# A diffusion backbone on eight cores: where two bias tables are exponentiated, how attention A's units leave PSUM, and when the second norm's second half comes

## The chip, the cores and the metric

The program runs on all eight cores of one Trainium2 chip, with no exchange between them. Cores 0 to 3 each take one latent sequence of 1024 tokens, cores 4 to 7 each take four prompts of 256 tokens. All eight run the same instructions on different data. The metric is the device time of the slowest core in microseconds (us); the number given for a kernel is the median of its runs.

Names of engines: PE is TensorE, ACT is ScalarE, DVE is VectorE, POOL is GpSimd, SP is SyncE.

## The reference

Four layers are computed; each has three attention branches and an MLP. Shown is the part that the change concerns.

```python
def layer(x, l):
    h = rmsnorm(x, g_norm1[l]) * (1 + m[1]) + m[0]            # first norm
    qa, ka, va, qb, kb, vb, qc, kc, vc, gates = project(h)
    # A: differential attention, 4 heads of 128 values, two score maps a head
    o = softmax(q1 k1^T) v - lam * softmax(q2 k2^T) v
    oa = rmsnorm(o, g_subln) * (1 - lam_init)
    ob = gqa_attention(qb, kb, vb)                            # B: grouped queries
    # C: neighbourhood attention, a learned relative bias on the latent keys
    p = softmax(concat([q k^T * scale + bias, q k_ctx^T * scale]))
    oc = p @ concat([v, v_ctx])
    y = sum(gates[i] * (o_i @ w_branch[i]) for i in "abc")
    x = x + m[2] * (y @ w_out[l])
    h2 = rmsnorm(x, g_norm2[l]) * (1 + m[4]) + m[3]           # second norm
    x = x + m[5] * (square(relu(h2 @ w_ff1[l])) @ w_ff2[l])   # MLP
```

C's bias enters as a factor: exp(s + bias) = exp(s) * exp(bias). For each layer and each of four tiles of two heads the kernel holds a table of exp(bias), 128 x 2304 values in bf16, and multiplies it into the exponentials of the scores.

## The kernel before

Activations lie with features on the partitions: xT holds the residual stream in float32, hT the normed and modulated input in bf16, 8 tiles of 128 features by two halves of 512 tokens. Weights pass through a ring of four slots of 1 MB (wring), filled by POOL's DMAs in an order written out ahead of time (weight_blocks).

A layer is a row of stages: the head (A's projections), the stream (all three attentions), the merge (gates and branch projections), the output projection O, and the MLP's two halves F (64 groups of 8 matmuls with 512 columns) and E (16 groups of 32).

**The stream** has 212 steps: 80 for A, 80 for B, 52 for C. In a step PE computes scores of two heads (L736) into one of two pairs of PSUM banks, ACT takes their exponential (act_exp: L1059, L1062) into a ring of six buffers (pring), and PE multiplies them with the values three steps later (L777), into banks 4 to 6. Scores of step n wait for the exponential of step n-2. Between these, PE does pieces of other work that a plan puts at fixed steps (fill_plan): projections of B and C (L837, L848), rotations (L815), square sums, and blocks of the modulation of the later stages. Every ten steps of A are one unit: a tile of Q and a half of the queries.

**A unit of A is read out** by DVE (dve_unit_read) once its values are summed. A head's 128 sums and the softmax's denominator lie side by side in PSUM, 129 columns a block, three blocks in banks 4 and 5 each and one of each map in bank 6. Two reciprocals of the denominators (L1321, L1322), a block of the modulation if one is due (L1224), two multiplications out of PSUM into raw (L1326, L1329), then the difference of the maps (L1333). The second multiplication signals RAW, and PE's first values of the next unit wait for it.

**The four bias tables.** Tables 0 and 1 lie in the buffer nf, table 2 in the arena, table 3 in rf; the last 512 columns of table 1 lie in the arena too (the edge table). POOL loads each from HBM (pool_bias) behind the modulation's weight blocks 5, 6 and 7 (TABLE_BEHIND), in the first steps of the stream, as nf also holds the norms' intermediate (dve_xnorm, L1241, read by act_affine, L993) until then. ACT exponentiates each in place (act_table, L1069, L1070) behind steps 22, 42, 62 and 130 (TABLE_AT). DVE multiplies them in from step 162 on (dve_bias). In the merge nf holds the running sum.

**The second norm** lies over the end of O and the start of F. The squares of each feature tile are summed by POOL (L1613), one matmul with ones adds over the partitions (pe_added_sum, L641), ACT makes the reciprocal root (act_rstd: Ln L981, Exp L984), DVE multiplies (dve_xnorm) and ACT applies scale and shift (act_affine). The second half's sum stands behind F's group 1 on PE; F's groups 0 to 7 use the first half, group 8 is the first that needs the second.

All engines run their instructions in the order written; a wait holds everything behind it on its engine.

## Time and profile before

| | us |
|---|---|
| runs | 2847.51, 2848.92, 2852.72 |
| median | 2848.92 |
| the profiled execution, whole | 2849.25 |
| its span, core 0 (the slowest) | 2848.2 |
| spans of cores 1 to 7 | 2826.9, 2823.7, 2846.5, 2835.1, 2845.0, 2837.4, 2847.6 |
| PE busy | 2697.5 (95%) |
| ACT busy | 1550.9 (54%) |
| DVE busy | 1345.1 (47%) |
| POOL busy | 292.6 (10%) |

Busy time is an average over stages with different limits, so it tells little by itself. The page's chain of work that ended last has PE with 80% of the span, DMA and ACT with 5% each and DVE with 4%. A wait names the engine that stood idle and what released it.

### The profile page before, as it was taken

Reading aid. Unit: us, or ns where it says so; the run is one execution under the profiler, and the core shown is the slowest. Engines: PE = TensorE matmul, PEld = TensorE weight load, DVE = VectorE, ACT = ScalarE, POOL = GpSimd, SP = SyncE. Lnnn points to the kernel's source line nnn. Section 1 sums busy time; section 2 is a strip of 40 time slices with the busy share of each in tenths; the row PEclk is TensorE's granted clock in tenths of the full one; section 3 lists DMA queues with packets and bytes.
Section 4 is the critical chain, followed back from the end, with each engine's and each line's share of the span. In section 5 each row is a group of like instructions: output and inputs, shape, how many; then the busy total and the mean of one; then the engine's idle time right before and its main releaser. Section 6 shows DMA issues by size and latency. Waiting matters only on the chain.

```text
span 2848.2 us, 57267 instructions; the slowest of 8 cores (2823.7 to 2848.2 us)
## 1 busy us (share of the span) xinstructions
PE 2697.5 (95%) x20592; PEld 1346.8 (47%) x20592; DVE 1345.1 (47%) x2282; ACT 1550.9 (54%) x1972; POOL 292.6 (10%) x404
## 2 busy tenths in 40 slices
PE   4899999999989999999998999999999899999998
PEld 1455544444445554444445555444444555444443
DVE  2665544541456464453165636454216664545412
ACT  4699842530469983252058997244216899525311
POOL 1100000201110000110211000020021000002011
PEclk9999999999999999999999999999999999999999
DMA  9665354444475544434438444444435741444442
GB/s 197 144 114 99 67 92 87 77 74 75 93 141 92 99 84 80 83 74 75 79 96 150 78 89 95 74 85 80 81 62 119 133 78 50 77 81 75 89 75 74
DMA packets 80109, 261.13 MB, mean 92 GB/s; under 512 B 21472, under 2 KB 31328, under 8 KB 60896
## 3 DMA queue, kind: packets, MB, share of 16 engines
q0 software_dynamic: 52864, 214.52, 43.2%
q1 hardware_dynamic: 26976, 42.94, 4.1%
q8 instruction: 179, 2.93, 0.4%
q14 instruction: 90, 0.74, 0.1%
HBM read 424.75 MB, written 41.94 MB: 164 GB/s over the span
## 4 chain that ended last, share of the span: by engine, by line
PE 80%; DMA 5%; ACT 5%; DVE 4%; issue 4%; POOL 1%; DVEq 0%; ACTq 0%; POOLq 0%; SPq 0%
PE psall L936 16%; PE psall L923 15%; PE psall L868 11%; PE psall L777 7%; PE psall L736 7%; PE psall L879 6%; PE psall L837 5%; DMA nf<-rbx 4%; PE psall L907 3%; PE psall L673 3%; PE psall L848 2%; ACT pring L1062 2%; ACT pring L1059 2%; PE psall L622 1%; DMA identb<-ident 1%
## 5 line engine op out<-in xcount | busy, mean ns | idle before, releaser
L1062 ACT ACTIVATE pring<-psall,sm_s 128x1024 bf16<-128x1024 f32 x464 | 503.4, 1121 | 49.8 <-PE psall L736 41.9
L923 PE MATMUL psall<-hT_s,wring 128*128 128x512 bf16 x2048 | 444.6, 379 | 4.6 <-ACT hT_s L993 4.6
L936 PE MATMUL psall<-arena,wring 128*128 128x512 bf16 x2048 | 443.3, 379 | 0.0
L777 PE MATMUL psall<-arena,pring 128*128 128x65 bf16 (+1 forms) x6784 | 406.6, 205 | 19.0 <-DVE pring L1290 5.8
L777 PEld LDWEIGHTS psall<-arena,pring 128*128 128x128 bf16 x6784 | 345.7, 98 | 158.3 <-issue 71.1
L1059 ACT ACTIVATE pring<-psall 128x1024 bf16<-128x1024 f32 x384 | 391.9, 1025 | 36.4 <-PE psall L736 31.0
L736 PE MATMUL psall<-arena 64*128 64x256 bf16 (+2 forms) x2688 | 336.6, 306 | 52.1 <-ACT pring L1062 36.6
L868 PE MATMUL psall<-hT_s,wring 128*128 128x512 bf16 x1536 | 364.9, 379 | 0.0
L1132 ACT ACTIVATE rf<-psall,sm_s 128x512 f32<-128x512 f32 x192 | 132.0, 687 | 354.8 <-PE psall L868 354.7
L976 ACT ACTIVATE sqb<-xT_s 128x512 bf16<-128x512 f32 x144 | 88.6, 626 | 427.8 <-DVE xT_s L1478 420.4
L923 PEld LDWEIGHTS psall<-hT_s,wring 128*128 128x128 bf16 x2048 | 200.3, 98 | 246.9 <-issue 7.5
L936 PEld LDWEIGHTS psall<-arena,wring 128*128 128x128 bf16 x2048 | 200.4, 98 | 241.6
L1493 DVE TENSOR_TENSOR arena<-rf 128x512 bf16<-128x512 f32 x256 | 178.9, 699 | 245.8 <-ACT rf L1150 245.8
L1150 ACT ACTIVATE rf<-psall 128x512 f32<-128x512 f32 x256 | 152.5, 596 | 259.2 <-PE psall L923 254.4
L1478 DVE SCALAR_TENSOR_TENSOR xT_s<-psall,mT,xT_s 128x512 f32<-128x512 f32 x128 | 95.6, 749 | 392.7 <-PE psall L936 352.2
L837 PE MATMUL psall<-hT_s,wring 128*128 128x512 bf16 x832 | 254.5, 388 | 4.3 <-DVE arena L1408 3.1
L868 PEld LDWEIGHTS psall<-hT_s,wring 128*128 128x128 bf16 x1536 | 148.6, 98 | 177.6 <-issue 1.5
L879 PE MATMUL psall<-arena,wring 128*128 128x512 bf16 x768 | 197.1, 379 | 0.0
L736 PEld LDWEIGHTS psall<-arena 64*128 64x128 bf16 x2688 | 99.1, 94 | 159.0 <-issue 110.4
L1462 DVE TENSOR_TENSOR raw<-psall,rf 128x512 f32<-128x512 f32 x128 | 88.5, 691 | 150.1 <-PE psall L879 147.5
L673 PE MATMUL psall<-hT_s,wring 128*128 128x512 bf16 x512 | 121.7, 389 | 7.4 <-DMA identb<-ident 5.5
L993 ACT ACTIVATE hT_s<-nf,mT,modA 128x512 bf16<-128x512 f32 x128 | 96.1, 805 | 43.6 <-DVE nf L1241 42.1
(126 smaller groups left out, 2379.1 us busy)
## 6 DMA issues: line engine op xcount, KB each, us to landing
wring<-w_ff POOLq DMA_DIRECT2D x64, 1024.0 KB, 8.7
wring<-w_mod POOLq DMA_DIRECT2D x48, 1024.0 KB, 11.6
wring<-w_gb POOLq DMA_DIRECT2D x48, 768.0 KB, 8.0
wring<-w_qkv POOLq DMA_DIRECT2D x28, 1024.0 KB, 9.0
nv<-stage SPq DMA_DIRECT2D x72, 256.0 KB, 2.3
nkT<-stage SPq DMA_DIRECT2D x72, 256.0 KB, 2.4
wring<-w_o POOLq DMA_DIRECT2D x8, 1024.0 KB, 9.3
xT_s<-xT POOLq DMA_DIRECT2D x4, 1024.0 KB, 19.1
```

The lines of the kernel that those rows point to most:

```text
L673: mm = pe.matmul(bank(name), wv[:, k, j * 128:(j + 1) * 128], hT[:, k, h * 512:(h + 1) * 512], start=k == 0, stop=k == 7)
L736: mm = pe.matmul(ps[:, 2 * (i % 2) + x, o:o + n], KT(mix, st.j, kt * 128, (kt + 1) * 128)[p, :], QT(mix, st.j, st.qp * 512 + q0, st.qp * 5 ...
L777: mm = pe.matmul(value_sums(mix, x, c % 4), pring[:, i % NP, x, e:e + 128], V_and_one(mix, kt, st.j, x), start=st.first and opens, stop=st ...
L837: mm = pe.matmul(out, wv[:, k, j * 128:(j + 1) * 128], hT[:, k, h * 512:(h + 1) * 512], start=k == 0, stop=k == 7)
L868: i = pe.matmul(bank(("G", l, c, h, br)), gv[:, k, c % 2 * 128:(c % 2 + 1) * 128], hT[:, k, h * 512:(h + 1) * 512], start=k == 0, stop=k == 7)
L879: i = pe.matmul(bank(("B", l, c, h, br)), bv[:, k, c % 2 * 128:(c % 2 + 1) * 128], OT(br * 4 + k, h * 512, (h + 1) * 512), start=k == 0, s ...
L923: mm = pe.matmul(bank(("F", l, j, h)), wv[:, k, j % 4 * 128:(j % 4 + 1) * 128], hT[:, k, h * 512:(h + 1) * 512], start=k == 0, stop=k == 7)
L936: mm = pe.matmul(bank(("E", l, c, h)), wv[:, j, :], arena[:, j * 1024 + h * 512:j * 1024 + (h + 1) * 512], start=j == 0, stop=j == 31)
L1059: act.activation(out=pring[:, i % NP, :, :], in_=ps[:, 2 * (i % 2):2 * (i % 2) + 2, :], func=AF.Exp, scale=0.125).then_inc(EXP.sem, EXP.do ...
L1062: act.activation(out=pring[:, i % NP, :, :], in_=ps[:, 2 * (i % 2):2 * (i % 2) + 2, :], func=AF.Exp, bias=smc("mb", st.col), scale=0.125). ...
L1150: act.activation(out=rf[:, n % 4, :], in_=bank(("F", l, j, h)), func=AF.Relu).then_inc(EVA.sem, EVA.done(("F", l, j, h)))
L1493: dve.tensor_tensor(out=arena[:, j * 1024 + h * 512:j * 1024 + (h + 1) * 512], in0=rf[:, n % 4, :], in1=rf[:, n % 4, :], op=ALU.mult).then ...
```

## The change

Three things are moved or rewritten, and the buffers that they need.

1. Tables 0 and 1 of layers 1 to 3 are loaded and exponentiated in the MLP of the layer in front: loaded behind weight blocks 1 and 4 of F, exponentiated on ACT behind F's groups 24 and 40. For that the norms' intermediate leaves nf for the first four buffers of pring, read as float32 (normed). Tables 2 and the edge part, now with a semaphore of its own, are loaded behind modulation block 6 and exponentiated behind steps 85 and 95; table 3 stays at 130. In layer 0 tables 0 and 1 are loaded behind blocks 7 and 8 and exponentiated behind steps 55 and 75.
2. A unit of A is copied out of PSUM as it is, denominators and all, in two copies; RAW is signalled behind the second. Reciprocal and one multiplication then work on the copy, in place.
3. The second half's sum stands behind F's group 2 in place of 1, and what follows it on ACT and DVE comes a group later too.

In order of the file: the tables of numbers, the buffers, pe_ffn, act_ffn, dve_unit_read, gpsimd_program.

```diff
-TABLE_BEHIND = (5, 6, 7)
-TABLE_AT = {22: 0, 42: 1, 62: 2, 130: 3}
+TABLE_IN_MLP = (24, 40)
+TABLE_AT = {85: (2,), 95: ("edge",), 130: (3,)}
+TABLE_AT_FIRST = {55: (0,), 75: (1,), 85: (2,), 95: ("edge",), 130: (3,)}
...
-        raw = sb("raw", [128, 2, 512], F32)
+        raw = sb("raw", [128, 2, 516], F32)
...
+        def normed(k):
+            t = pring[:, :, :, :].rearrange("p a x b -> p (a x b)")[:, k % 4 * 1024:(k % 4 + 1) * 1024]
+            return t.bitcast(F32)
...
-                if i == 1:
+                if i == 2:
                     pe_added_sum(pe, l, 1, HALVES, 1)
...
-                if n == 1:
+                if n == 2:
                     act_rstd(act, l, 1, 1)
-                if 2 <= n < 6:
-                    act_affine(act, l, 1, 2 * n - 4, 1)
-                    act_affine(act, l, 1, 2 * n - 3, 1)
+                if 3 <= n < 7:
+                    act_affine(act, l, 1, 2 * n - 6, 1)
+                    act_affine(act, l, 1, 2 * n - 5, 1)
+                if n in TABLE_IN_MLP and l + 1 < DEPTH:
+                    act_table(act, l + 1, TABLE_IN_MLP.index(n))
...
-            dve.reciprocal(part_view(rr[:, p, :], ((4, 2), (1, 3))), psum_view(4, 128, ((512, 2), (129, 3))))
-            dve.reciprocal(part_view(rr[:, p, 3:8], ((4, 2),)), psum_view(6, 128, ((129, 2),))).then_inc(
-                AND.sem, AND.done(("r", l, mix, g)))
+            dve.tensor_copy(out=raw[:, :, 0:387], in_=psum_view(4, 0, ((512, 2), (1, 387))))
             dve_unit_mod(dve, l, mix, g)
-            dve.wait_ge(AND.sem, AND.at("r", l, mix, g))
-            dve.tensor_tensor(out=part_view(raw[:, 0, :], ((512, 2), (128, 3), (1, 128))),
-                              in0=psum_view(4, 0, ((512, 2), (129, 3), (1, 128))),
-                              in1=part_view(rr[:, p, :], ((4, 2), (1, 3), (0, 128))), op=ALU.mult)
-            dve.tensor_tensor(out=raw[:, :, 384:512], in0=psum_view(6, 0, ((129, 2), (1, 128))),
-                              in1=part_view(rr[:, p, 3:8], ((4, 2), (0, 128))), op=ALU.mult).then_inc(
+            dve.tensor_copy(out=raw[:, :, 387:516], in_=psum_view(6, 0, ((129, 2), (1, 129)))).then_inc(
                 RAW.sem, RAW.done((l, mix, g)))
             dve.wait_ge(RAW.sem, RAW.at(l, mix, g))
...
+            dve.tensor_tensor(out=sums, in0=sums, in1=part_view(rr[:, p, :], ((4, 2), (1, 4), (0, 128))),
+                              op=ALU.mult).then_inc(AND.sem, AND.done(("n", l, mix, g)))
...
-                if b[0] == "mod" and b[2] in TABLE_BEHIND:
-                    pool_bias(pool, l, b[2] - TABLE_BEHIND[0])
+                if b[0] == "mod" and b[2] == 6 or b[0] == "mod" and l == 0 and b[2] in (7, 8):
+                    pool_bias(pool, l, {6: 2, 7: 0, 8: 1}[b[2]])
+                if b[0] == "f" and b[2] in (1, 4) and l + 1 < DEPTH:
+                    pool_bias(pool, l + 1, (1, 4).index(b[2]))
```

**The order on ACT, layer 0's MLP.** L1150 is F's Relu, L981 and L984 the reciprocal root of the second half, L993 its scale and shift. Before:

```order
L1150 ACTIVATE rf<-psall 128x512 x2
L981 ACTIVATE rs<-psall,epsc 128x512
L984 ACTIVATE rs<-rs 128x512
L1150 ACTIVATE rf<-psall 128x512
L993 ACTIVATE hT_s<-nf,mT,modA 128x512 x2
...
L1150 ACTIVATE rf<-psall 128x512 x58
```

and now (the same are L1159, L988, L991, L1000; L1079 is a table):

```order
L1159 ACTIVATE rf<-psall 128x512 x3
L988 ACTIVATE rs<-psall,epsc 128x512
L991 ACTIVATE rs<-rs 128x512
L1159 ACTIVATE rf<-psall 128x512
L1000 ACTIVATE hT_s<-pring,mT,modA 128x512 x2
...
L1159 ACTIVATE rf<-psall 128x512 x18
L1079 ACTIVATE nf<-nf 128x2304
L1159 ACTIVATE rf<-psall 128x512 x16
L1079 ACTIVATE nf<-nf 128x1792
L1159 ACTIVATE rf<-psall 128x512 x23
```

The reciprocal root stands one Relu later, the norm's intermediate is read from pring, and two tables of layer 1 stand among the Relus.

**The order on POOL, the first steps of layer 1's stream.** The rows with rbx load tables. Before:

```order
L1561 DMA wring<-w_mod 128x4096
L1599 DMA nf<-rbx 128x2304
L1561 DMA wring<-w_mod 128x4096
L1596 DMA arena<-rbx 128x512
L1597 DMA nf<-rbx 128x1792
L1561 DMA wring<-w_mod 128x4096
L1599 DMA arena<-rbx 128x2304
L1561 DMA wring<-w_mod 128x4096 x3
```

and now:

```order
L1577 DMA wring<-w_mod 128x4096 x2
L1612 DMA arena<-rbx 128x2304
L1614 DMA arena<-rbx 128x512
L1577 DMA wring<-w_mod 128x4096 x4
L1577 DMA wring<-w_qkv 128x4096
```

The two transfers into nf are gone from here, and table 2's comes one modulation block earlier, with the edge part. They stand now in layer 0's MLP, behind the second and the fifth block of w_ff:

```order
L1577 DMA wring<-w_ff 128x4096 x2
L1612 DMA nf<-rbx 128x2304
L1628 TENSOR_TENSOR raw<-sqb 128x512
L1628 TENSOR_TENSOR raw<-raw,sqb 128x512 x5
...
L1577 DMA wring<-w_ff 128x4096
L1628 TENSOR_TENSOR sqb<-raw,sqb 128x512
L1577 DMA wring<-w_ff 128x4096
L1612 DMA nf<-rbx 128x1792
L1577 DMA wring<-w_ff 128x4096 x8
```

**The order on DVE, a unit of A read out in layer 0**, before:

```order
L1321 RECIPROCAL rr<-psall 128x2x3
L1322 RECIPROCAL rr<-psall 128x2
L1326 TENSOR_TENSOR raw<-psall,rr 128x2x384
L1329 TENSOR_TENSOR raw<-psall,rr 128x2x128
L1333 SCALAR_TENSOR_TENSOR rs<-raw,neglam 128x512
```

and now:

```order
L1334 COPY raw<-psall 128x2x387
L1336 COPY raw<-psall 128x2x129
L1339 RECIPROCAL rr<-raw 128x8
L1344 TENSOR_TENSOR raw<-raw,rr 128x8x128
L1348 SCALAR_TENSOR_TENSOR rs<-raw,neglam 128x512
```

PSUM is read by the first two rows alone; the multiplication has 8 x 128 elements in one instruction.

## Rows read from the trace of the kernel before

**Rows 1.** Waits of core 0, whole span (engine line <- releaser: us in total, times, longest).

```profile
ACT nf L1070 <- DMA nf<-rbx: 22.1, 4, 6.0
PE psall L736 <- ACT pring L1062: 36.6, 30, 6.7
PE psall L641 <- POOL sqb L1613: 9.0, 5, 3.1
PE psall L777 <- DVE raw L1329: 5.6, 21, 0.8
```

**Rows 2.** Stretches of layer 1 (window, length, busy per engine, PEclk, DMA share, GB/s).

```profile
820.73:842.10 21.37, 13.98 (x155) 8.09 (x154) 9.62 (x20) 13.92 (x16) 2.64 (x5) 0.87 1.02 172
870.84:883.49 12.65, 12.18 (x155) 7.51 (x153) 9.19 (x19) 11.82 (x16) 0.53 (x1) 1.00 0.42 76
883.49:897.32 13.83, 12.65 (x156) 7.74 (x155) 9.20 (x19) 13.66 (x16) 0.53 (x1) 1.00 0.47 87
897.32:910.04 12.72, 12.18 (x155) 7.48 (x153) 9.30 (x20) 11.81 (x17) 0.53 (x1) 1.00 0.42 75
910.04:923.21 13.17, 11.95 (x155) 7.19 (x154) 9.10 (x19) 11.91 (x16) 0.53 (x1) 1.00 0.45 83
923.21:935.50 12.29, 11.40 (x131) 6.08 (x130) 8.85 (x17) 11.80 (x15) 0.00 (x0) 1.00 0.10 31
935.50:946.71 11.21, 10.75 (x157) 6.32 (x156) 6.72 (x13) 11.11 (x13) 4.71 (x8) 1.00 0.74 112
969.17:981.54 12.37, 11.04 (x132) 5.96 (x130) 4.87 (x9) 12.14 (x12) 0.53 (x1) 1.00 0.45 90
```

**Rows 3.** The same view, steps 15 to 85 of layers 0 to 3; layer 3's 65 to 85.

```profile
124.70:224.77 100.07, 87.75 (x1079) 53.20 (x1078) 64.71 (x135) 88.88 (x109) 5.84 (x11) 0.97 0.68 119
820.73:923.21 102.48, 90.04 (x1079) 54.30 (x1078) 64.79 (x135) 89.11 (x110) 5.82 (x11) 0.95 0.68 119
1515.76:1615.94 100.18, 88.99 (x1079) 53.74 (x1078) 64.77 (x135) 89.00 (x109) 5.84 (x11) 0.97 0.68 119
2209.02:2308.63 99.61, 87.62 (x1015) 52.38 (x1014) 64.57 (x132) 88.89 (x109) 4.78 (x9) 0.97 0.57 102
2283.50:2308.63 25.13, 23.11 (x245) 13.27 (x243) 18.26 (x36) 23.62 (x31) 0.00 (x0) 1.00 0.02 4
```

**Rows 4.** Timeline of layer 1 at step 22 (start, length, instruction [idle before <- releaser]).

```profile
838.07 2.12 ACT L1070 ACTIVATE nf<-nf 128x2304 bf16<-128x2304 bf16 x1 [5.76 <-DMA nf<-rbx]
```

**Rows 5.** Transfers into nf, issue to landing.

```profile
DMA to landing us min/median/max: 22.9/25.5/27.7
```

**Rows 6.** Timeline of one unit of A read out, layer 1, units 4 and 5.

```profile
880.16 0.20 DVE L1321 RECIPROCAL rr<-psall 128x6 f32<-128x6 f32 x1 [0.58 <-PE psall L777]
880.51 0.96 DVE L1326 TENSOR_TENSOR raw<-psall,rr 128x768 f32<-128x768 f32 x1
881.38 0.41 DVE L1329 TENSOR_TENSOR raw<-psall,rr 128x256 f32<-128x256 f32 x1
881.94 1.07 PE L777 MATMUL psall<-arena,pring 128*128 128x129 bf16 x16 [0.17 <-DVE raw L1329]
883.98 0.69 DVE L1372 COPY rf<-psall 128x512 f32<-128x512 f32 x1 [1.32 <-PE psall L837]
884.78 0.49 DVE L1374 TENSOR_SCALAR tmpb<-rf,sm_s 128x512 bf16<-128x512 f32 x1
885.47 0.39 PE L815 MATMUL psall<-tmpb,permb 128*128 128x512 bf16 x1
```

**Rows 7.** Timeline of layer 1's MLP, its first groups.

```profile
1228.51 1.17 POOL L1613 TENSOR_TENSOR sqb<-raw,sqb 128x512 bf16<-128x512 f32 x1
1229.82 0.38 PE L641 MATMUL psall<-sqb,ones 128*128 128x512 bf16 x1 [1.47 <-POOL sqb L1613]
1230.04 20.23 PE L923 MATMUL psall<-hT_s,wring 128*128 128x512 bf16 x93
1238.34 1.51 ACT L993 ACTIVATE hT_s<-nf,mT,modA 128x512 bf16<-128x512 f32 x2
```

60 lines of the change are left out of this document (36 added, 24 removed).

## The prediction

> **What bounds the kernel now.** I read the page's busy shares first: PE 95%, everything else near half. So only what makes PE stand idle, or run slowly, can be won. Next the list of waits: it shows which idle time of PE another engine ends, and in [rows 1] the reader is to see one wait of ACT on a transfer, four times, 22.1 us together and up to 6.0 us each, and behind it PE waiting for ACT's exponentials (36.6 us in 30 waits, the longest 6.7). Then the timeline at that place [rows 4]: ACT reaches table 0's exponential behind step 22 and stands 5.76 us, since the table has not landed; a transfer into nf takes 22.9 to 27.7 us from issue to landing [rows 5]. The queue there is full: the DMA share of the stretch is 1.02 [rows 2]. PE, two steps ahead at most, runs dry.
>
> Then stretches of ten steps, one unit of A each, which cost the same work every time. In [rows 2] a stretch without a table takes 12.65 to 13.17 us, with a table 13.83, and the one in which ACT waits for the transfer 21.37, at a granted clock of 0.87: part of it PE ran at 1.2 GHz in place of 2.4, after its idle time. ACT is busy 11.8 of 12.65 us and PE 12.18, so A is close to both engines' limit and a table's exponential has little room in it. The MLP is another matter: its one wait of over a microsecond on PE is that before the second norm's sum [rows 7].
>
> The profiled execution took 2849.25 us whole, 0.33 more than the median 2848.92; I work against the former and take 0.3 off at the end.
>
> **Tables leave A's steps.** Before, steps 15 to 85 take 100.07, 102.48, 100.18 and 99.61 us in layers 0 to 3 [rows 3]. Clean, they are five stretches of 12.65, one of 12.72 and one of 13.17 [rows 2], 89.1 us together; in layer 3, where less of the modulation is left, the last two are 25.13 [rows 3], so 5 x 12.65 + 25.13 = 88.4. That gives 102.48 - 89.1 = 13.4 in layer 1, 100.18 - 89.1 = 11.1 in layer 2, 99.61 - 88.4 = 11.2 in layer 3. This takes the wait, the slow clock behind it and the three exponentials together, as the stretches hold them all. Layer 0 keeps two tables in A, later: table 0 at 55 costs 13.83 - 12.65 = 1.2, table 1 at 75 falls into a stretch with 1.26 us of ACT idle (13.17 against 11.91), so I take 0.4 for it. No transfer is waited for: the table rides behind block 7 at the latest some 20 steps ahead. 100.07 - 89.1 - 1.6 = 9.4. Sum: 45.1. From below, the transfers that stay in the queue (table 2, the edge part) may still delay something there: 40. From above, layers 0 and 2 may have stretches as short as layer 3's: 48.
>
> **Table 2 and the edge part enter B, all four layers.** In A the table adds 13.66 - 11.82 = 1.84 us to ACT's busy time of a stretch, and the stretch is then ACT's busy time and 0.17 more (the stretch from 883.49 [rows 2]). At 85 the stretch has 11.80 of ACT in 12.29: with 1.84 it is 13.64 + 0.17 = 13.81, 1.5 longer. At 95 it has 11.11 in 11.21, so the edge part (512 columns, estimated by the slope from a table at 0.5 us) counts in full: 0.5. Together 2.0 a layer, 8.0 in all. Bounds: table 3 at 130, the nearest row in B, makes its stretch 12.37 against 11.21 of the one at 95, so 1.2 with the edge part hidden, 4.8 in all; 2.8 with both durations in full, 11.2 in all. I take 8.0, as ACT is the fuller engine at 85 and 95.
>
> **Tables 0 and 1 in the MLP.** Behind groups 24 and 40 ACT is held some 2 us (2.12 for the larger one [rows 4]). A group lasts 1.74 us (93 matmuls in 20.23 [rows 7]) and four banks stand between PE and ACT's Relu, so PE would have to be held 3 groups, 5 us. Cost nothing; if that cover were gone it would be 2 us each, 12 in all. No other function set is needed: the root's Ln and Exp already stand among the Relus in the order of ACT. On POOL each transfer is issued behind a weight block; the weights behind it have a ring of three blocks, 24 groups or 42 us, ahead, and a transfer into nf takes at most 27.7 even in a full queue [rows 5]. Nothing.
>
> **A unit read out.** From the first reciprocal (880.16) to the end of the second multiplication (881.79) is 1.63 us; PE's first values wait 0.17 of it [rows 6], 5.6 us over 21 waits [rows 1]. Two PSUM operations of 768 and 256 elements take 0.96 and 0.41, which is 1.07 ns an element. The copies have 774 and 258, so 0.97 and 0.41, started at once, overlapping 0.09 as the two multiplications do, with the modulation's 0.1 between: RAW at 1.38, 0.25 earlier. A wait shrinks by the smaller of itself and 0.25: I take 3.0 of the 5.6. What is late next is DVE itself: reciprocal (0.2), a multiplication of 1024 elements (0.41 + 768 x 1.07 = 1.23) and three handovers of 0.1 put the difference 1.4 us later than now. Behind it is 1.32 us of idle time before L1372, and 0.20 between the end of L1374 (885.27) and the rotation (885.47) that needs it [rows 6]. With PE 0.17 earlier, 1.32 + 0.20 - 0.17 = 1.35 against 1.4: covered, and nothing to spare. Bounds: 5.6 won, or, with a multiplication 0.4 us dearer, 0.3 lost in each of some 28 units, 9 in all.
>
> **The second norm's sum.** PE waits 1.47 us a layer for POOL's last addition, which ends at 1229.68 [rows 7]. Group 2 would run from 1228.35 to 1230.09 in that time, so the sum behind it waits no more: 1.47 won. Late next: the last scale and shift, which now ends at 1239.85. The sum's matmul moves from 1229.82 to 1230.09, and Ln now has group 2's Relu ahead of it, which stood behind the root before: 0.3 to 0.6 later, I take 0.5: 1240.35. Group 8 starts at 1230.3 + 5 x 1.74 = 1239.0, and needs the eighth tile with its last matmul at 1240.5. No wait, or 0.1. 1.4 x 4 = 5.5; from below 3 if the chain slips by half a us more, from above 5.9.
>
> **Sum.** 45.1 - 8.0 + 3.0 + 5.5 = 45.6. 2849.25 - 45.6 = 2803.65, less 0.3: 2803. The slowest core is the one I read; cores 1 and 2, with shorter waits at step 22, end some 20 us earlier and gain less, so the cores draw together and none of them takes over the lead by this. A core may still meet a stretch at 1.2 GHz of its own, a few us.
>
> **Rivals.** (1) *DVE becomes late in A.* The difference comes so late that the rotation, and through it the stretch, waits. For it: 1.35 us of room against 1.4. Against it: the DVE rows on float32 all keep to 1.07 ns an element. It gives 2803 + 3 lost + 9 = 2815. The Trainium skill (VectorE: DVE Perf Modes, Rules for kernel authors) says on matmul output to accept one element a cycle, or to copy it to SBUF first if many operations follow, and to keep the number of chained operations low; here one multiplication follows, which by that rule is a pass too many, and this rival is what it would look like.
> (2) *The tables cost in B what they cost in full, and the queue still holds something up*: 11.2 in place of 8.0, 40 in place of 45.1: 2803 + 3 + 5 = 2811. For it: DMA share near 1 in the first 35 steps with the modulation's weights alone. Against: no wait of PE on those weights in the stream.
> (3) *Slower: the MLP's weights come late.* Six table transfers stand in the queue in front of F's weights. The blocks have 42 us from issue to use, so each table would have to stretch that past 42 before PE waits at all, and past 42 + 7.6 before six of them eat the gain of 45.6; at 54 us each it is 6 x 12 = 72 lost against 45.6 won, 2875. [rows 5] shows 27.7 at most with a full queue, and the MLP's queue is not full.
> (4) *More is won*, as the clock falls less elsewhere too and the upper ends come, 48 in A and 5.6 at the units: 2797.
>
> **Chances.** The forecast 0.66, with a range of its own from 2798 to 2809; (1) 0.12; (2) 0.14; (3) 0.02; (4) 0.06. Runs of this kernel tell a change from none at about 0.2%, 5.7 us. Every case but (3) is beyond that on the faster side; for several small losses adding up to no change I keep 0.02 out of the others. So faster 0.96, same 0.02, slower 0.02. The range reaches from (4) into (1): 2795 to 2815.
>
> **What would show it.** Right: no wait of ACT on a transfer into nf; stretches of A all between 12.4 and 13.3 us in layers 1 to 3; the stretches from 85 and 95 at about 13.8 and 11.7; no wait of PE before the added sum of the second half; Relus with a table among them and PE unbroken at groups 24 to 45. Wrong: the rotation L815 or ACT's square waiting for DVE in A (rival 1); PE waiting on w_ff (rival 3); a wait of PE on the second half's h at group 8 above 0.5 us; a table in layer 0 that still waits for its transfer.

## The result

The changed kernel takes 2822.16 us (median of 4 runs, 2819.42 to 2825.43). In the runs taken beside it before takes 2850.7, and the ratio is 0.9898 with a 95% interval of 0.9886 to 0.991: faster by 1.0%. Predicted were 2803 us, with a range of 2795 to 2815. The direction was right, the size was not: of the 45.6 us that the sum promised, the two profiled executions show 26.8 (2849.25 to 2822.47), and the time lies outside the range. In some executions the cores of one die ran at a lower granted clock and took longer; the ratios leave those out, and as the kernel before did not take the same time in every set of runs, kernels of different sets are compared by their ratios.

Three of the eight cores after, by the view of the cores: core 0, which the prediction read, the fastest and the slowest (before the spans were 2823.7 to 2848.2, 2838.8 on their mean):

```profile
core 0: 2817.6 us, clock 0.994
...
core 2: 2807.5 us, clock 0.994
...
core 4: 2821.4 us, clock 0.993
```

The slowest core is now core 4, and the mean over the eight is 2813.9: 24.9 less than before on the mean, 26.8 on the slowest. All views of the changed kernel below are of core 4. Its page, busy shares and two of the DMA queues:

```profile
PE 2689.0 (95%) x20592; PEld 1344.7 (48%) x20592; DVE 1380.6 (49%) x2282; ACT 1549.4 (55%) x1972; POOL 292.3 (10%) x404
...
q0 software_dynamic: 52864, 214.52, 43.9%
...
q8 instruction: 179, 2.93, 0.4%
```

DVE has 35 us more work than before (1345.1), the second pass over each unit. The last line has not been used so far; it explains something below.

**The waits** (engine, line <- releaser: us in total, times, longest). No wait of ACT on a transfer into nf is left ([rows 1] had 22.1 us), the wait for POOL's sum is left only at the very end, and PE stands 23.0 us for exponentials where it stood 43.6: the 36.6 for L1062 (now L1069) are 5.6, but the 7.0 for L1059 (now L1066) have grown to 17.4. ACT's wait for the unit's sum of squares has grown from 3.8 us to 10.5, and PE's for the rows that the rotation needs from 0.2 to 1.5. The last two rows are PE standing for nothing that the trace names, 15.0 us; one of the experiments is about them:

```profile
PE psall L743 <- ACT pring L1066: 17.4, 15, 2.0
PE psall L743 <- ACT pring L1069: 5.6, 20, 0.4
PE psall L648 <- POOL sqb L1628: 3.1, 1, 3.1
ACT ss L1087 <- DVE ss L1354: 10.5, 26, 0.5
PE psall L822 <- DVE tmpb L1390: 1.5, 5, 0.5
PE psall L784 <- issue: 7.8, 9, 2.1
PE psall L743 <- issue: 7.2, 17, 2.3
```

and two rows of the kernel before, to be read beside them and [rows 1]:

```profile
PE psall L736 <- ACT pring L1059: 7.0, 9, 1.5
ACT ss L1078 <- DVE ss L1338: 3.8, 20, 0.5
```

**Stretches of ten steps in layer 1** (window: length, busy time of PE, PEld, DVE, ACT, POOL, PEclk, DMA share, GB/s), from steps 15, 45, 65, 75, 85, 95 and 125. They answer to [rows 2]:

```profile
815.23:829.41 14.18, 12.47 (x155) 7.57 (x154) 10.41 (x20) 12.00 (x15) 2.13 (x4) 1.00 1.06 169
855.60:868.26 12.66, 12.27 (x155) 7.65 (x154) 10.31 (x19) 11.79 (x16) 0.53 (x1) 1.00 0.49 87
881.36:894.29 12.93, 12.40 (x155) 7.64 (x154) 10.48 (x20) 11.79 (x15) 0.53 (x1) 1.00 0.45 83
894.29:907.30 13.01, 12.00 (x156) 7.25 (x154) 10.23 (x20) 12.01 (x16) 0.53 (x1) 1.00 0.40 73
907.30:922.09 14.79, 12.63 (x132) 6.43 (x131) 9.49 (x18) 14.03 (x17) 0.00 (x0) 0.88 0.23 55
922.09:933.53 11.44, 10.81 (x157) 6.31 (x156) 6.82 (x13) 11.40 (x14) 4.71 (x8) 1.00 0.77 112
955.99:968.36 12.37, 11.05 (x131) 5.96 (x130) 4.87 (x9) 12.13 (x11) 0.53 (x1) 1.00 0.34 72
```

The 21.37 us of step 15 are down to 14.18. The stretch with table 2 takes 14.79, not the 13.81 of the working, and its clock is 0.88. The edge part costs 0.23 (11.44 against 11.21).

**Steps 15 to 85 of layers 0 to 3**, and layer 0's stretches with table 0 and table 1; they answer to [rows 3]:

```profile
122.49:219.55 97.06, 88.45 (x1079) 54.03 (x1078) 72.69 (x135) 86.68 (x107) 6.45 (x12) 0.96 0.70 120
815.23:907.30 92.07, 86.20 (x1080) 53.00 (x1078) 72.58 (x136) 83.18 (x106) 5.30 (x10) 1.00 0.68 117
1502.07:1592.24 90.17, 86.11 (x1079) 52.81 (x1078) 72.64 (x135) 82.92 (x105) 5.39 (x10) 1.00 0.68 118
2190.97:2280.64 89.67, 84.44 (x1015) 51.35 (x1014) 72.31 (x132) 83.01 (x105) 4.33 (x8) 1.00 0.58 101
176.83:192.39 15.56, 13.56 (x156) 8.31 (x154) 10.30 (x19) 14.06 (x17) 0.53 (x1) 0.89 0.42 71
205.33:219.55 14.22, 12.00 (x155) 7.21 (x154) 10.26 (x19) 13.37 (x16) 0.53 (x1) 1.00 0.41 74
```

Together 369.0 us against 402.4 before: 33.4 won, where the working had 45.1 for the tables and 3.0 for the units.

**A unit read out** (timeline of layer 1: start, length, instruction), one unit. It answers to [rows 6]:

```profile
865.20 0.96 DVE L1334 COPY raw<-psall 128x774 f32<-128x774 f32 x1 [0.47 <-PE psall L784]
866.15 0.42 DVE L1336 COPY raw<-psall 128x258 f32<-128x258 f32 x1
866.98 1.23 DVE L1344 TENSOR_TENSOR raw<-raw,rr 128x1024 f32<-128x1024 f32 x1
868.31 0.75 DVE L1348 SCALAR_TENSOR_TENSOR rs<-raw,neglam 128x512 f32<-128x512 f32 x1
868.98 0.69 DVE L1388 COPY rf<-psall 128x512 f32<-128x512 f32 x1
869.77 0.49 DVE L1390 TENSOR_SCALAR tmpb<-rf,sm_s 128x512 bf16<-128x512 f32 x1
870.40 0.38 PE L822 MATMUL psall<-tmpb,permb 128*128 128x512 bf16 x1
871.43 0.68 DVE L1354 TENSOR_REDUCE ss<-rs 128x4 f32<-128x512 f32 x1
872.21 0.30 ACT L1087 ACTIVATE ss<-ss,epsl 128x4 f32<-128x4 f32 x1 [0.40 <-DVE ss L1354]
```

Before, L1372 (now L1388) had 1.32 us of idle time ahead of it. Now it follows the difference at once, at 868.98, and the rotation comes 0.14 after the row that it needs.

**Table 2** in the stretch from 85 (timeline of layer 1, ACT and PE):

```profile
908.31 2.11 ACT L1079 ACTIVATE arena<-arena 128x2304 bf16<-128x2304 bf16 x1
912.00 0.40 PE L743 MATMUL psall<-arena 64*128 64x256 bf16 x4 [2.00 <-ACT pring L1066]
```

PE stands 2.00 us for the exponential that is queued behind the table, and from 912.30 the clock is at half (1.2 GHz) for 3.41 us.

**The second norm's sum** (timeline of layer 1's MLP), to be read beside [rows 7]:

```profile
1216.83 1.17 POOL L1628 TENSOR_TENSOR sqb<-raw,sqb 128x512 bf16<-128x512 f32 x1
1218.23 0.38 PE L648 MATMUL psall<-sqb,ones 128*128 128x512 bf16 x1
1218.45 21.83 PE L930 MATMUL psall<-hT_s,wring 128*128 128x512 bf16 x100
```

The sum waits for nobody any more, and behind it PE runs on unbroken, past group 8.

### The profile page after: what moved, and what is told of

The parts are those of the page before. It is cut to its first block, busy times and chain, and to the rows that moved or that the text cites. A ratio compares the mean times of both kernels' runs of the same rounds, so it can differ in the third digit from the quotient of the medians.

```text
span 2821.4 us, 57317 instructions; the slowest of 8 cores (2807.5 to 2821.4 us)
## 1 busy us (share of the span) xinstructions
PE 2689.0 (95%) x20592; PEld 1344.7 (48%) x20592; DVE 1380.6 (49%) x2282; ACT 1549.4 (55%) x1972; POOL 292.3 (10%) x404
## 3 DMA queue, kind: packets, MB, share of 16 engines
q8 instruction: 179, 2.93, 0.4%
## 4 chain that ended last, share of the span: by engine, by line
PE 85%; ACT 5%; issue 4%; DVE 4%; DMA 1%; POOL 0%; DVEq 0%; ACTq 0%; POOLq 0%; SPq 0%
PE psall L943 16%; PE psall L930 15%; PE psall L875 12%; PE psall L784 8%; PE psall L743 8%; PE psall L844 6%; PE psall L886 6%; PE psall L914 3%; PE psall L680 3%; PE psall L855 3%; ACT pring L1066 2%; ACT pring L1069 2%; PE psall L629 1%; PE psall L832 1%; DMA identb<-ident 1%
## 5 line engine op out<-in xcount | busy, mean ns | idle before, releaser
L1069 ACT ACTIVATE pring<-psall,sm_s 128x1024 bf16<-128x1024 f32 x464 | 503.1, 1119 | 53.9 <-PE psall L743 47.1
L1066 ACT ACTIVATE pring<-psall 128x1024 bf16<-128x1024 f32 x384 | 391.1, 1024 | 37.8 <-PE psall L743 33.0
L743 PE MATMUL psall<-arena 64*128 64x256 bf16 (+2 forms) x2688 | 335.3, 305 | 32.9 <-ACT pring L1066 17.4
L1159 ACT ACTIVATE rf<-psall 128x512 f32<-128x512 f32 x256 | 152.4, 595 | 247.0 <-PE psall L930 242.7
L1000 ACT ACTIVATE hT_s<-pring,mT,modA 128x512 bf16<-128x512 f32 x128 | 96.1, 805 | 44.5 <-DVE pring L1253 43.1
## 6 DMA issues: line engine op xcount, KB each, us to landing
wring<-w_mod POOLq DMA_DIRECT2D x48, 1024.0 KB, 13.8
```

Source lines behind the costliest of these rows:

```text
L743: mm = pe.matmul(ps[:, 2 * (i % 2) + x, o:o + n], KT(mix, st.j, kt * 128, (kt + 1) * 128)[p, :], QT(mix, st.j, st.qp * 512 + q0, st.qp * 5 ...
L1066: act.activation(out=pring[:, i % NP, :, :], in_=ps[:, 2 * (i % 2):2 * (i % 2) + 2, :], func=AF.Exp, scale=0.125).then_inc(EXP.sem, EXP.do ...
L1069: act.activation(out=pring[:, i % NP, :, :], in_=ps[:, 2 * (i % 2):2 * (i % 2) + 2, :], func=AF.Exp, bias=smc("mb", st.col), scale=0.125). ...
L1159: act.activation(out=rf[:, n % 4, :], in_=bank(("F", l, j, h)), func=AF.Relu).then_inc(EVA.sem, EVA.done(("F", l, j, h)))
```

## The experiments

Where the text speaks of the mean of the cores, it is the mean over the eight cores of the profiled execution: a core's own bad luck is 7 us and more in either kernel, and the mean is steadier. The mean moves too: between two profiles of the changed kernel by 3.0 us over the whole span, nearly all of it in the head (0.9) and in steps 15 to 85 (1.7), and by 0.1 at most in steps 0 to 15 and 85 to 105.

**One part alone, the norm (e1).** Before, with these edits and their like on ACT and DVE:

```diff
-                if i == 1:
+                if i == 2:
                     pe_added_sum(pe, l, 1, HALVES, 1)
```

> The kernel before with the second norm's second half a group later and nothing else. The prediction's term was 5.5 us won (bounds 3 to 5.9); in the profile of the changed kernel the four F stages are 6.1 us shorter in sum. If the term is that edit's own, this run is 5.5 to 6 us faster than before (2845), and PE has no wait before the added sum of the second half. The rival: the F stages were shortened by something else too (the tables gone from the start of the next stream, POOL's queue in another order); then this run wins clearly less, 3 us or under.

Measured: ratio 0.998 (0.9971 to 0.9989), 5.7 us faster. The first half of the MLP takes 449.1 us over the four layers, 455.3 before and 449.2 in the changed kernel. The waits of this kernel still have the transfer, and POOL's sum only at the end:

```profile
ACT nf L1070 <- DMA nf<-rbx: 21.8, 4, 6.2
...
PE psall L641 <- POOL sqb L1613: 3.1, 1, 3.1
```

The term of 5.5 holds, and is that edit's own.

**One part alone, the copies (e2).** Before, with the change's read-out:

```diff
-            dve.reciprocal(...)
+            dve.tensor_copy(out=raw[:, :, 0:387], in_=psum_view(4, 0, ((512, 2), (1, 387))))
             dve_unit_mod(dve, l, mix, g)
-            dve.tensor_tensor(...)
+            dve.tensor_copy(out=raw[:, :, 387:516], in_=psum_view(6, 0, ((129, 2), (1, 129))))
...
```

> The kernel before with the units of A copied out of PSUM, then divided, and nothing else. Theory 1 (the gain and the loss cancel: RAW comes 0.25 us earlier, but the difference comes 1.37 us later and the rotation and the square sum now wait 0.10 and 0.13 us in each unit): within 2 us of before. The prediction's term: 3.0 us won. The rival, DVE late in A as the cause of the missing 17 us: 5 to 9 us slower than before.

Measured: ratio 1.0014 (0.9986 to 1.0042). The waits of this kernel's slowest core:

```profile
ACT ss L1078 <- DVE ss L1342: 8.3, 21, 0.5
...
PE psall L777 <- DVE raw L1324: 0.2, 1, 0.2
```

PE's wait for raw is gone as worked out, 5.6 us to 0.2. What it bought is seen by stretch, on the mean of the cores over four layers: steps 0 to 15 take 1.4 us less, steps 15 to 85 0.4 more, steps 85 to 105 1.1 more. In layer 1 the stretch from 45 gains (12.58 to 12.37), that from 55, with a table, loses (13.82 to 14.05). The stretch from 85 has no table in this kernel, and loses all the same (12.30 to 12.61). There the rows show what replaces the wait for raw: over steps 85 to 105 PE stands 2.0 us for DVE's part of the rotation (rf, L1367) and 0.3 for its input (tmpb, L1378), where before it stood 1.2 and nothing (four layers, mean of the six cores whose PE records are complete). So a gain at one place is given back at another, and by stage nothing is left over steps 0 to 105 (569.4 us against 569.3). DVE as the culprit for the missing 17 us is out; a gain of the size of the 3.0 lies within the interval, and is neither shown nor excluded by it.

**The changed kernel without the copies (e3).** The same edit taken back in the changed kernel.

> The changed kernel with the units read out as before (divide out of PSUM), tables and norm changed. Theory 1 (the copy is neutral by itself): within 2 us of the changed kernel, 2820 to 2824. The rival (DVE's longer chain holds the stretches, above all where a table is exponentiated in them): 2811 to 2815. The prediction's own step would make it 3 us slower than the changed kernel, 2825.

Measured: 2828.05 us, ratio 0.9904 (0.9889 to 0.9918), against the changed kernel's 0.9898. By stage it is 2.1 us longer over steps 0 to 105 than the changed kernel on the mean of the cores, and 4.0 longer than the second profile of that kernel (551.8, 549.7, 547.8). The rival (DVE's chain is what holds A) falls: without the chain nothing is won. It falls although the sign that the prediction gave for it is there, ACT's longer wait for the sum of squares and PE's at the rotation. The part that both pairs of kernels show is steps 0 to 15, 1.3 to 1.4 us shorter with the copies (80.0 to 78.6, 79.9 to 78.6); beyond it the changed kernel wins 0.8 to 2.7 us by them in its two profiles, no more than two profiles of one kernel differ by.

**The tables three steps earlier (e4).**

```diff
-TABLE_AT = {85: (2,), 95: ("edge",), 130: (3,)}
-TABLE_AT_FIRST = {55: (0,), 75: (1,), 85: (2,), 95: ("edge",), 130: (3,)}
+TABLE_AT = {82: (2,), 92: ("edge",), 130: (3,)}
+TABLE_AT_FIRST = {62: (0,), 72: (1,), 82: (2,), 92: ("edge",), 130: (3,)}
```

> The changed kernel with the tables in the stream three steps earlier in their stretch of ten: behind steps 82, 92 and 130 in layers 1 to 3, and behind 62, 72, 82, 92 and 130 in layer 0. Theory 2 (behind a step that ends in 5 ACT is full with the unit's square, roots and exponentials, so a table is paid whole and PE falls to 1.2 GHz behind it; behind one that ends in 2 it costs 1.2 us as at 42 and 62 before): the stretch with table 2 takes 13.3 to 13.8 us in place of 14.0 to 14.8, layer 0's with tables 0 and 1 some 3 us less together, 4 to 8 us faster than the changed kernel, 2814 to 2818. The rival (a table costs its own 1.8 us wherever it stands in A and B, and the slow clock comes of other things): same as the changed kernel within 2 us, 2820 to 2824.

Measured: 2816.54 us, ratio 0.9882 (0.9845 to 0.9919); on the mean of the cores 2807.8 against 2813.9, and steps 15 to 105 take 463.6 against 471.1. The stretches of layer 1 from 75 (table 2 behind 82), 85 (the edge part behind 92) and 95, in that kernel's slowest core, 5:

```profile
894.12:908.19 14.07, 12.22 (x156) 7.38 (x155) 10.97 (x20) 13.66 (x17) 0.53 (x1) 1.00 0.47 87
908.19:920.37 12.18, 11.30 (x132) 5.96 (x130) 8.85 (x17) 12.18 (x18) 0.00 (x0) 1.00 0.17 46
920.37:931.53 11.16, 10.71 (x157) 6.29 (x156) 6.81 (x13) 11.07 (x13) 4.72 (x8) 1.00 0.71 106
```

and the only wait of PE for the exponential behind the table there (timeline):

```profile
907.48 0.39 PE L743 MATMUL psall<-arena 64*128 64x512 bf16 x2 [0.84 <-ACT pring L1069]
```

In layers 1 and 2 the stretch from 75 takes 1.0 us more with table 2 (14.06 against 13.04), in layer 3, where it is shorter without one, 1.6 (13.96 against 12.38); the stretch with the edge part takes no more than without it, and the clock stays at 1.00. The expectation had 13.3 to 13.8 for the stretch, so the table is dearer than at 42 and 62 before. Over steps 75 to 105 of layers 1 to 3 the two instructions together cost 0.8 us a layer here and 2.2 in the changed kernel, against a kernel that has next to nothing of either (the tables in one column, below). So the position sets the price: the same instructions cost less than half three steps earlier. Behind a step that ends in 5, ACT has the unit's square, two roots and the tile's own functions to do in the next five steps; PE stands 2.00 us in one piece, and the 3.41 us behind it run at 1.2 GHz. Behind a 2 it stands 0.84. Why the same work of ACT delays PE less there is read from the order of the two timelines and was not tested by itself.

**Layer 0's loads later (e5).** On top of the last:

```diff
-                if b[0] == "mod" and b[2] == 6 or b[0] == "mod" and l == 0 and b[2] in (7, 8):
-                    pool_bias(pool, l, {6: 2, 7: 0, 8: 1}[b[2]])
+                if b[0] == "mod" and b[2] == 6 or b[0] == "mod" and l == 0 and b[2] in (9, 10):
+                    pool_bias(pool, l, {6: 2, 9: 0, 10: 1}[b[2]])
```

> The kernel with the stream's tables three steps earlier (e4), and layer 0's loads of tables 0 and 1 issued behind the modulation's blocks 9 and 10 in place of 7 and 8. In e4 the stretch from step 35 of layer 0 takes 15.6 us over the cores against 12.7 in layers 1 and 2, with PE standing 2.6 to 2.9 us at step 41 on four cores, on nothing that the trace shows. Theory 3 (the full DMA queue of 129 to 163 us, in which the two tables ride with the weights, is what PE stands for): that stretch falls to 13.2 or less on the mean of the cores, and the kernel is 2 to 3 us faster than e4, 2813 to 2815. The rival (the stall belongs to the place, whatever is in the queue): the stretch stays above 14.5 and the time at e4's 2816.5.

Measured: 2812.13 us, ratio 0.9873 (0.9848 to 0.9898). The stretch from 35 of layer 0 falls from 15.6 to 13.5 on the mean of the cores. But kernels that leave these loads where they were have 13.5 (the one without the copies), 13.8 (table 2 in the head, below), 14.5 and 14.4 (the changed kernel, twice) there. The place varies by 2 us between profiles of equal loads, so this run does not show that the later loads did it. Inconclusive.

**PE's instructions shifted (e6).** The stalls with "issue" as their releaser wait for nothing that the trace names. They stand at the same few steps on whichever cores have one. Ahead of the first modulation block:

```diff
+            if l == 0 and b == 0 and j0 == 0:
+                for _ in range(64):
+                    pe.matmul(ps[:, bk, col:col + 1], wv[:, 0, 0:128], cs[:, 0:1], start=True, stop=True)
```

> e4 with 64 more tiny matmuls (and their 64 weight loads) on PE ahead of the very first modulation block, where PE stands waiting for weights anyway; they are overwritten, the result is the same. PE's stalls on nothing that the trace shows stand at counts of PE's instructions that differ by whole multiples of 256 (7355, 7611, 7869; 12988; 19132; 24763; 30139). Theory 4 (PE's instructions arrive in pieces of a fixed number, and a piece is late when the queue is full): with 128 more ahead of them the stalls keep to the same counts from the program's start, so they come 128 instructions earlier in the work: none at steps 197 and 204 of layer 0 but one between them, near 200, none at step 21 of layer 1 but near 15 to 18. The rival (the stall is a property of the work at those steps, such as its operands or a bank): they stay at steps 41, 197, 204, 210 of layer 0, 21 and 206 of layer 1, 31 and 195 of layer 2. The time is that of e4 within 3 us.

Measured: 2816.72 us in the one run, as e4. Stalls over 0.6 us in layers 0 to 2 and the place of each, counted in PE's instructions (matmuls, weight loads and the waits of its sequencer) from the program's start, over the cores whose records are complete, with the layer and step of each below:

```
e4       2238  4539  7355  7611  7869  12988  19132  24763  30139
step     0/41 0/112 0/197 0/204 0/210   1/21  1/206   2/31  2/195
shifted  1979  7099  7355  7869 13756  16059  18875  19132  19388  24508  30395  30653
step     0/30 0/188 0/193 0/206  1/40  1/110  1/195  1/203  1/210   2/20  2/198  2/205
```

The counts of either kernel differ by whole multiples of 256, give or take 3, and the two share one grid (7355, 7869, 19132 stand in both). The steps are others: none is left at 0/41, 0/197, 1/21 or 2/31, and there are new ones at 0/30, 0/193, 1/40 and 2/20. The expectation's own places were not all met: nothing stands between steps 15 and 18 of layer 1, and the next one there is at 1/40, three multiples further on. So a stall falls on a grid of instruction counts and does not belong to the work; which points of the grid have one is another matter. The longest of the shifted kernel, on core 2 (timeline):

```profile
350.67 0.33 PE L787 MATMUL psall<-arena,pring 128*128 128x65 bf16 x3 [3.39 <-issue]
```

What arrives at that grid is in the page above: the queue named "instruction" moves 179 packets, 2.93 MB, so 16384 bytes each. Of all 648 stalls of PE over 0.6 us with "issue" as releaser, in the fourteen profiles of eight cores, each ends within 0.7 to 1.9 us after the end of one of these packets, 601 of them 1.2 to 1.7 us after it. For that 3.39 us: the packet started at 348.45, ended at 349.40, and PE went on at 350.67. 179 x 256 is 45,824, and PE executes 45,787 instructions, 41,184 matmuls and weight loads and 4,603 waits and the like. (The count of packets alone is not exact: the shifted kernel has 45,915 instructions and 179 packets too.) The Trainium skill (Perfetto Trace Analysis, The 4-stage abstract model) has instructions of 64 bytes, by which a packet would hold 256 of them; the grid agrees. The Trainium skill also says (DMA: Bandwidth & Descriptors, Queues, rings and completion order) that each DMA engine takes turns between the queues it has work for, a packet at a time, so that a packet of instructions would stand behind others' packets; with that the trace agrees: in five profiles (before, changed, e4, e6, e12) 81% of 244 stalls have a share of q0 over 0.85 in the 6 us that end 2 us before the stall does, while of the whole span 20% has it.

**Table 2 in the head (e7).** On top of e4, in layers 1 to 3:

```diff
+                    if l:
+                        pool_bias(pool, l, 2)
                     pool.wait_ge(MMD.sem, MMD.at("V", l, "A", 2))
...
-                if b[0] == "mod" and b[2] == 6 or b[0] == "mod" and l == 0 and b[2] in (7, 8):
+                if l == 0 and b[0] == "mod" and b[2] in (6, 7, 8):
...
-TABLE_AT = {82: (2,), 92: ("edge",), 130: (3,)}
+TABLE_AT = {-1: (2,), 1: ("edge",), 130: (3,)}
```

where -1 stands for ahead of step 0.

> e4 with table 2 and the edge part of layers 1 to 3 loaded in the layer's head, where the queue is at 0.13 of its share, and exponentiated ahead of the stream's first step and behind its step 1, where ACT is busy 5.3 of 8.2 us. Price of table 2 in the stream by e4: the stretch from 75 takes 14.06 against 13.04, 1.0 us a layer, 3 in all. Theory 3 adds that the loads no longer stand in the full queue of steps 5 to 25, where layers 1 to 3 lose 1.0 to 1.5 us a layer: then 4 to 7 us faster than e4 in all, 2810 to 2813. The rival (the stretches 15 and 25 stay as they are, as the modulation's weights alone fill the queue): 3 us or less, 2814. Something is lost instead if the first scores wait for ACT: up to 2.3 us a layer, then e4's time or 3 us more.

Measured: 2811.88 us, ratio 0.986 (0.9835 to 0.9885). ACT exponentiates it while the head's last projections run, 793.29 to 795.41 in layer 1 (core 5, the slowest), and the stretches from 75 and 85 are as if there were no table:

```profile
793.29 2.12 ACT L1079 ACTIVATE arena<-arena 128x2304 bf16<-128x2304 bf16 x1
...
891.79:904.80 13.01, 11.99 (x155) 7.25 (x154) 10.23 (x20) 11.91 (x15) 0.53 (x1) 1.00 0.43 79
904.80:917.26 12.46, 11.46 (x131) 6.08 (x130) 9.50 (x18) 11.80 (x15) 0.00 (x0) 1.00 0.15 41
```

On the mean of the cores head and steps 0 to 15 together take 325.2 us, 325.4 in the changed kernel: nothing is lost there. The stretches with the stalls keep 13.6 (layer 1 from 15) and 13.1 us (layer 2 from 25), 13.8 and 14.2 in the changed kernel. The time, 4.7 us under e4's (6.3 by the ratios), lies where the expectation put it for the case that both effects come, the table's price and the loads leaving the full queue. By stage only the price of table 2, 3 us, is shown; of the loads little or nothing, and 1.2 us of the rest lie in layer 0, which the edit does not touch. So that hit was in part luck.

**Both together (e8).** The edits of e5 and e7.

> e5 and e7 together, the candidate that is to beat both kernels. If their gains are of separate places they add up: 6 to 9 us faster than e4, 2807 to 2811, ratio to before about 0.985. If the slowest core is set by something else by then (a core's own stalls in C or at the start): no faster than the better of e5 and e7.

Measured: 2809.38 us, ratio 0.9857 (0.9838 to 0.9877), 2802.8 on the mean of the cores against 2801.3 and 2803.4 for each alone. The time is within the 2807 to 2811 expected for gains that add up, but the kernel is not faster than the better of the two, which was the other case. The gains do not add up; this agrees with the doubt about the later loads.

**The tables in one column (e9).** The changed kernel, with ACT's instruction for table 2, the edge part and layer 0's tables 0 and 1 cut to one column, and DVE taking table 3 throughout. The kernel leaves most of the exponentials out, so its output is not the reference's:

```diff
-            act.activation(out=bias_table(j), in_=bias_table(j), func=AF.Exp)
+            t = bias_table(j)[:, 0:1] if j == 2 or l == 0 and j < 2 else bias_table(j)
+            act.activation(out=t, in_=t, func=AF.Exp)
```

> The changed kernel with table 2, the edge part and layer 0's tables 0 and 1 loaded as before but exponentiated in one column only, so their place in the stream costs ACT almost nothing; the bias is taken from table 3 throughout, so the output is not the reference's. This measures what these exponentials cost in all. By the profile of the changed kernel the stretches from 85 and 95 should fall from 103.6 to 94 us over the four layers (9.5 won, against the 8.0 that the prediction charged) and layer 0's steps 15 to 85 from 95.2 to about 91.5 (3.7, against 1.6 charged). Theory 2 (what is missing in A is the tables' price, and the rest is there anyway): 12 to 14 us faster than the changed kernel, 2809. What then remains over the prediction's clean stretches (89.1 and 88.4 us a layer for steps 15 to 85) is 6 to 8 us and is not the tables'. The rival (the tables' loads and exponentials explain all of it): 20 us faster, 2802.

Measured: 2806.65 us, ratio 0.9848 (0.9832 to 0.9863), by the ratios some 14 us less than the changed kernel. By stage, on the mean of the cores, steps 85 to 105 fall from 103.6 to 95.3 and layer 0's 15 to 85 from 95.2 to 92.1: 8.3 and 3.1, 11.4 in all, where 9.5 and 3.7 were expected. The other 3.5 of the 14.9 by which the mean of the cores fell (2813.9 to 2799.0) lie in stages that the edit does not touch, and are about what two profiles of one kernel differ by. Steps 15 to 85 of layer 0, and the stretches of layer 1 from 85 and 95, core 0:

```profile
123.34:215.24 91.90, 83.07 (x1065) 52.87 (x1078) 72.55 (x135) 83.53 (x108) 6.46 (x12) 1.00 0.81 133
902.77:915.22 12.45, 10.99 (x128) 6.08 (x130) 9.49 (x18) 11.89 (x16) 0.00 (x0) 1.00 0.28 65
915.22:926.43 11.21, 10.38 (x155) 6.32 (x157) 6.82 (x13) 11.11 (x14) 4.71 (x8) 1.00 0.68 105
```

The clock is at 1.00 throughout. With no table in them, steps 15 to 85 take 363.5 us over the four layers, not the 355.7 that the working called clean (89.1 x 3 + 88.4).

The 8.3 us are close to the 8.0 that the prediction charged for the tables in B, but its two terms were each off, and cancel. Against this kernel table 2 costs 1.9 us a layer, not 1.5 (57.7 us in the four stretches from 85, 50.1 here), and the edge part 0.2, not 0.5 (45.9, 45.1). What B takes beyond that is the copies' (94.3 us in steps 85 to 105 before, 95.4 with the copies alone, 95.3 here).

**Half of the weights (e10).** The kernel with table 2 in the head, loading half of each of the modulation's blocks 4 to 11 in layers 1 to 3. It leaves the other half of the weights out, so its output is not the reference's:

```diff
+            if kind == "mod" and l and b[2] >= 4:
+                n = 2048
...
```

> e7 (table 2 in the head) with only half of each of the modulation's weight blocks 4 to 11 loaded in layers 1 to 3, the other half of the buffer left as it is, so the output is not the reference's. e7 showed that taking the table out of the queue does not remove the losses of the stretches from 15 and 25, which remain at 12.8 to 13.6 us. Theory 4 (PE's instructions arrive in pieces of 256 and are late where the queue is full, whoever fills it): the stalls at step 21 of layer 1 and 31 of layer 2 are gone on nearly all cores, steps 15 to 85 fall from 91.1, 90.2 and 89.2 us to 89 or less, and the kernel is 3 to 5 us faster than e7. The rival (the stalls are part of the fetch however idle the queue is): stalls at the same steps on as many cores, the time of e7 within 2 us.

Measured: 2806.38 us, ratio 0.9847 (0.9829 to 0.9864). Stalls over 0.6 us in steps 15 to 85 of layers 1 to 3, as cores of eight at each place:

```
                                  1/21   2/31
table 2 in the head, first        7      3
table 2 in the head, again        5      5
half of the weights               2      0
```

Steps 15 to 85 of these layers take 90.6, 89.6 and 89.1 against 91.1, 90.2 and 89.2. Fewer bytes in the queue, fewer stalls: 10 of 16 places become 2. The gain is 1.2 us in A, less than the 3 to 5 expected; on the mean of the cores the whole is 1.4 us shorter (2799.9 against 2801.3), and the larger difference between the two medians is in no place that the edit touches.

**The changed kernel (e11) and e7 (e12) again,** on one chip.

> The changed kernel itself, on the chip of the others of this set. Its ratio to before was 0.9898 (0.9886 to 0.991). All theories: the same again, 0.988 to 0.992. If its median moves by more than 3 us, differences of that size between sets are not to be explained.

> e7 once more with more rounds beside the changed kernel: is a version with table 2 in the head faster than the changed kernel on the same chip? By e7 it is 10 us faster (2812 against 2822, ratio to before 0.986). Expected 2808 to 2814, and not overlapping the changed kernel's runs.

Measured: the changed kernel 0.9897 (0.9881 to 0.9913), from four runs of 2818.24 to 2823.73; table 2 in the head 0.9853 (0.9832 to 0.9874), from two, 2807.88 and 2808.93. They do not overlap: the version with tables three steps earlier in layer 0 and table 2 in the head is 1.5% faster than before and 0.4% faster than the changed kernel. The changed kernel's mean over the cores was 2813.9 in its first profile and 2810.9 in this one, so a difference of 3 us between two means of the whole span says nothing.

## Why the prediction was wrong

By its own steps, first on the slowest cores, as it was made:

| | forecast | measured, core 0 before to core 4 after |
|---|---|---|
| tables leave A's steps 15 to 85 | -45.1 | -33.4, with the next line |
| units read out | -3.0 | (in it); steps 0 to 15: -1.4 |
| table 2 and edge in B, steps 85 to 105 | +8.0 | +9.2 |
| the norm's sum | -5.5 | -6.1 |
| elsewhere | 0 | +4.6 (head -1.8, 105 to 160 +1.6, C +3.0, merge +1.8) |
| sum | -45.6 | -27.1 (the span of the core -26.8; O is 0.1 shorter, the end 0.3 longer) |

**The step that failed is "Tables leave A's steps".** Its mechanism was right: the wait on the transfer is gone, and with it the slow clock. Before, the records show the clock at half for 24.3 us within these steps, on the mean of the cores and over four layers; after, for 4.7. Its size was not. The forecast for steps 15 to 85 was 402.4 - 45.1 - 3.0 = 354.3, and they take 369.0. The 14.7 between them are these:
- *The floor was too low, 7.8 us.* The one-column kernel has no table in these steps and still takes 363.5 where the working had 355.7. The working took the one clean stretch of 12.65, from 45, for five stretches. The other four, from 15, 25, 35 and 55, had each a table in them before, or the wait, or what follows it, so that none had been seen clean ([rows 2] show it for 15 and 55). Without any they take 13.9, 13.0, 12.7 and 13.1 in layer 1, and that from 35 takes 14.6 in layer 0. The prediction's own sign for this step, all stretches of A in layers 1 to 3 between 12.4 and 13.3 us, is missed at the first of them (14.18 in the changed kernel). Part of the 7.8 is the stalls for instructions: 2.6 us over 0.6 each, on the mean of the cores over four layers in steps 15 to 85, and 1.7 us at half clock. The rest is in the stretches as such and was not traced further, so its cause stays open.
- *Layer 0's tables cost more, 3.9 us beyond the 1.6 charged.* 369.0 of core 4 against 363.5 is 5.5; 3.1 of it, 1.5 more than charged, is shown by taking the exponentials away. Of the other 2.4, 1.5 is what core 4 has over the mean of the cores (367.5), and 0.9 lies in layers 1 to 3, where the two kernels do the same in these steps. At 55 the price was taken from the stretch of 13.83, where the table stands behind step 62. Behind 55 the stretch takes 14.7 on the mean of the cores, behind 62 14.05. In the one-column kernel it takes 12.7, so table 0 cost 2.1, not 1.2, and table 1 at 75 1.2 (14.5 against 13.3), not 0.4. That is the choice that failed: the price of an instruction was carried over from one place in the ten steps to another.
- *The read-out, 3.0.* The trace agrees with each link of the working: RAW at 1.37 (worked out 1.38), PE's wait gone, the difference 1.37 later (1.4). "Covered, and nothing to spare" was the verdict, and where that unit was read it was so: L1388's 1.32 us of idle time are used up to the last tenth. But the step then booked the 3.0 as won, and left out of the sum that with nothing to spare some units come late. With the copies alone, 1.4 us are won ahead of step 15 and lost again by step 105, 1.1 of them in steps 85 to 105, where PE waits 1.2 us more for DVE at the rotation. The Trainium skill's rule that the prediction weighed (VectorE: DVE Perf Modes, Rules for kernel authors: copy out first if many operations follow, and keep their number low) would, as the prediction read it for a single multiplication, have it slower; measured is 1.0014 with an interval to both sides of 1. Neither the rule's side nor the forecast's is shown.

**Table 2 and the edge part in B** came out at 9.2 on core 4 (9.3 on the mean of the cores), inside the 4.8 to 11.2 given. The tables are 8.3 of the 9.3, by the one-column kernel; the other 1.0 is the copies', which the working booked as a gain everywhere. On core 4 in layer 1 the stretch from 85 takes 14.79, not 13.81. The working added ACT's busy time, 1.84, and 0.17 of idle time. ACT is busy 14.03 us, 0.39 more than that gives, and 0.76 of idle time stands beside it. In 0.35 of those ACT waits for a PE that runs at half clock behind its own 2.00 us of standing, and 0.41 is a wait for PE at the end of the stretch, where before it had 0.49 (11.80 in 12.29). The working had let the table fill that idle time; it did not, and the slow clock behind a burst was missing.

**The norm's sum** was right in place and near in size: 5.7 us alone by the ratio, 6.1 in the F stages, a little over the upper bound of 5.9.

**Tables in the MLP** at nothing was right: the second half of the norm aside, F and E are the same, and the weights of the MLP are never waited for.

**The choice of core.** On the mean of the cores, steps 15 to 85 took 395.0 before, 7.4 less than on core 0, which the working used for all four layers. Its stretch from 15 of layer 1 was the longest of eight (21.37, 19.6 on the mean), and only cores 5 and 7 took longer over steps 15 to 85 (403.0 and 403.2); core 2 took 382.6. The prediction said that the cores would draw together and gave that no price. The changed kernel has its own slowest core, which lies 7.5 us over the mean by stalls at other places (C and the merge cost it 3.0 and 1.8 more than core 0 took before, 1.4 and -0.7 on the mean). What a change wins on the mean of the cores, 24.9 here, would have been the better start.

**The rivals.** DVE late in A is not what happened: the kernel without the copies is not faster. The second rival (tables in B in full, the queue still holding something) is nearest in kind: B took 1.2 of its 3.2 us on core 4, though the tables are only 0.3 of that on the mean, and the queue does hold something up (1.2 us in A by the run with half of the weights). But its 2811 is still 11 short.

## What to carry to other kernels

A stretch may be called clean only if it has been seen clean at that place; where every sample of a place has a wait in it, what is behind the wait is not known, and the forecast has to carry that as a bound. The price of an instruction on a nearly full engine belongs to its position: here table 2 and the edge part cost 2.2 us a layer where they stand in a burst and 0.8 three steps earlier, and next to nothing in the stage in front, where ACT had idle time. Where a place is said to have nothing to spare, no gain is to be booked there. And a saving on the slowest core is worked out against the mean of the cores as well, since the slowest one is the slowest partly by its own luck.

## What the runs showed of the hardware

PE's instructions come by the DMA queues: its stalls without a releaser stand at counts that are 256 apart or a multiple, and each of 648 ends 0.7 to 1.9 us after a packet of 16384 bytes. Where the queue of weights is full (a share over 0.85 ahead of 81% of the stalls, in 20% of the span), a packet can be late, and PE stands for 0.6 to 3.4 us with nothing in the trace that it waits for. On the mean of the cores such stalls over 0.6 us add up to 6.7 us in the kernel before and 7.5 in the changed one, and to 12.4 in the kernel whose instructions are shifted by 128, in its one profile; the others have 5.9 to 8.3. That the shift did this, by the steps at which the packets fall due, is likely and was not repeated. Whether the order of the loads could be made to leave room for them was not tried.
